# One decoder layer on eight cores: heads in doubles on halves of the array, NSA quads first

## The diff under test

Two quads form a pair, one on each half. The base is the same for all stages: quad A of the pair has its queries and keys on rows 0 to 63 of the array and its values on columns 0 to 63, quad B on 64 to 127. A double is the same branch and the same two heads of both quads. The weights of q, out, gate and up, and down are laid out so that the two column halves of the array make different output columns of the same contraction tile, in the two halves (partitions) of one PSUM bank. No sum over halves is left, and the fold matmuls become transposes, or fall away. The order of the quads is turned around: NSA first, group B last. Gate and up columns of one 512-wide block lie side by side in one bank. The residual rows, the final gains and the output are held as 128 partitions of 1024.

```diff
-QUAD_ORDER = list(range(NSA_QUADS, QUADS)) + list(range(NSA_QUADS))
-
-NSA_ITEMS = [("s", 0), ("s", 1), ("c", 0), ("w", 0), ("c", 1), ("w", 1)]
-SWA_ITEMS = [("b", 0), ("b", 1)]
-ITEMS = [(q, b, pair) for q in QUAD_ORDER for b, pair in (NSA_ITEMS if q < NSA_QUADS else SWA_ITEMS)]
-N_ITEMS = len(ITEMS)
+PAIRS = [(0, 1), (2, 3), (4, 6), (5, 7)]
 N_SWA = 2 * (QUADS - NSA_QUADS)
-LAST_ITEM = {q: max(x for x, it in enumerate(ITEMS) if it[0] == q) for q in range(QUADS)}
-
-MASK_LAG, EXP_LAG, SCALE_LAG, TURN_LAG, COPY_LAG, VALUE_LAG, QUAD_LAG = range(1, 8)
-PROBS = 5
-QUAD_ENDS = {x + QUAD_LAG: q for q, x in LAST_ITEM.items()}
-ATT_STEPS = max(QUAD_ENDS) + 1
-
-
-VECS = [("g_mix", KT), ("g_ffn", KT), ("b_kv", KV_TILES), ("b_q", 4 * QUADS), ("pos", 2 * CMP_LEN),
+NSA_PAIRS = 2
+GROUPS = [(k, pair) for k in range(len(PAIRS)) for pair in range(2)]
+DOUBLES = [(k, branch, pair) for k, pair in GROUPS for branch in ("scw" if k < NSA_PAIRS else "b")]
+N_DOUBLES = len(DOUBLES)
+N_ITEMS = 2 * N_DOUBLES
+GROUP_OF = [GROUPS.index((k, pair)) for k, _, pair in DOUBLES]
+FIRST_Y = [GROUP_OF.index(g) for g in range(len(GROUPS))]
+LAST_Y = [max(y for y in range(N_DOUBLES) if GROUP_OF[y] == g) for g in range(len(GROUPS))]
+
+SCALE_LAG, TURN_LAG, COPY_LAG, VALUE_LAG, END_LAG = 1, 2, 2, 3, 4
+PROBS = 6
+GROUP_ENDS = {LAST_Y[g] + END_LAG: g for g in range(len(GROUPS))}
+ATT_STEPS = N_DOUBLES + END_LAG
...
-    x, last, todo = 0, 0, [(half, q) for q in QUAD_ORDER for half in range(2)]
+    for part in range(8):
+        unit("q", 0, part)
+        if part == 1:
+            steps.extend([("compressed", 0), ("turn_hidden", 1)])
+        if part == 3:
+            steps.append(("compressed", 1))
+    steps.append(("q_scale", 0))
+    for part in range(8):
+        unit("q", 1, part)
+        if part == 0:
+            unit("gate", 0)
+            steps.append(("gate_scale", 0))
+        if part == 1:
+            steps.append(("q_turn", 0))
+        if part == 2:
+            steps.append(("gate_fold", 0))
+    steps.extend([("q_scale", 1), ("q_turn", 1)])
+
+    todo = list(range(KT))
+    x = 0
     while todo:
         if x < ATT_STEPS:
             steps.append(("attend", x))
-        half, q = todo[0]
-        ready = LAST_ITEM[q] + QUAD_LAG + 1
-        if x >= ready and x - last >= (2 if x < N_ITEMS else 1) or x >= ATT_STEPS:
-            last = x
-            unit("out", *todo.pop(0))
-            if len(todo) == 1:
-                steps.append(("x2", 0))
+        u = todo[0]
+        if x > LAST_Y[u // 2] + END_LAG or x >= ATT_STEPS:
+            unit("out", todo.pop(0))
         x += 1
-    steps.extend([("x2", 1), ("x2_turn", 0), ("x2_turn", 1)])
+    steps.extend([("x2", 0), ("x2", 1), ("x2_turn", 0), ("x2_turn", 1)])
...
-PROB_PLACES = [RING + 11, RING + 12]
+PROB_PLACES = [RING + 11 + i for i in range(4)]
...
-           V_PLACES[0]: step_at("q_fold", 3) + 2, V_PLACES[1]: step_at("q_fold", 3) + 3,
-           **{place: step_at("attend", LAST_ITEM[2 * i + 1] + MASK_LAG) + 2 for i, place in enumerate(BIAS_PLACES)},
-           **{place: step_at("attend", N_ITEMS - 1 + VALUE_LAG) + 2 + i for i, place in enumerate(PROB_PLACES)}}
+           V_PLACES[0]: step_at("q_turn", 1) + 2, V_PLACES[1]: step_at("q_turn", 1) + 2.1,
+           **{place: step_at("attend", LAST_Y[1 + 2 * i] + 1) + 2 for i, place in enumerate(BIAS_PLACES)},
+           **{place: step_at("attend", ATT_STEPS - 1) + 2 + 0.1 * i for i, place in enumerate(PROB_PLACES)}}
...
+            def copy_turned(y):
+                _, tiles = keys_of(y)
+                for x in (2 * y, 2 * y + 1):
+                    act.wait_ge(turned, x + 1)
+                    if y >= 2:
+
+                        act.wait_ge(valued, y - 1)
+                    bank = banks[PROB_BANK[x % 2]]
+                    if tiles[0][1] == P:
+                        full = P * sum(1 for _, n in tiles if n == P)
+                        done = nc.scalar.activation(prob_t[:, x % 4, 0:full], bank[:, 0:full], ACT.Copy)
+                    for t, n in tiles:
+                        if n < P:
+                            done = nc.scalar.activation(prob_t[0:n, x % 4, P * t:P * (t + 1)],
+                                                        bank[0:n, P * t:P * (t + 1)], ACT.Copy)
+                    done.then_inc(copied, 1)
...
+            def mask_of(y):
+                k, branch, pair = DOUBLES[y]
+                n, _ = keys_of(y)
+                for x in (2 * y, 2 * y + 1):
+                    i = 2 * (PAIRS[k][x % 2] % NSA_QUADS) + pair
+                    tab = {"s": bias, "w": bias, "c": bias_c, "b": bias_b}[branch][:, i, :]
+                    start = negsink[:, i:i + 1] if branch == "b" else 3e38
+                    dve.wait_ge(masks_added, bias_ready(x))
+                    dve.wait_ge(scored, x + 1)
+                    if x >= PROBS:
+
+                        dve.wait_ge(turned, x - PROBS + 1)
+                    nc.vector.tensor_tensor_reduce(prob[:, x % PROBS, 0:n], banks[SCORE_BANK[x % 2]][:, 0:n], tab,
+                                                   -SCALE, start, ALU.add, ALU.min, stat_min[:, x:x + 1])\
+                      .then_inc(masked, 1)
...
+            def wide_unit(w, lhs, dsts, first, last, half_done):
+
+                for c in range(4):
+                    dst = banks[dsts[c // 2]][OWN * (c % 2):OWN * (c % 2 + 1), :]
+                    done = mm(dst, lhs, slot(("w", w))[:, BANK * c:BANK * (c + 1)], first, last)
+                    if last and c == 1:
+                        done.then_inc(half_done, 1)
+                return done
...
+            def out_unit(w, t):
+
+                if t == 0:
+                    pe.wait_ge(gates_made, 1)
+                pe.wait_ge(o_made, t // 2 + 1)
+                wide_unit(w, o_t[:, t, :], OUT_BANK, t == 0, t == KT - 1, out_first).then_inc(unit_done, 1)
...
+            def ff_unit(w, b, part):
                 if part == 0:
                     if b >= 2:
-                        pe.wait_ge(up_out if up else gate_out, b - 1)
-                    elif b == 0:
-                        pe.wait_ge(x2_made, 4)
-                    else:
-                        pe.wait_ge(x2_squared, up + 1)
-                if b == 0 and up == 0:
-                    pe.wait_ge(x2_scaled, 1 + part // 2)
-                rows = slot(("w", w)).rearrange("p (k c) -> p k c", k=UNIT_KT)
-                for i in range(UNIT_KT):
-                    side = OWN * (i % 2)
-                    done = mm(banks[ff_bank(b, up)][side:side + OWN, :], x2_g[:, UNIT_KT * part + i, :], rows[:, i, :],
-                              part == 0 and i < 2, part == 3 and i >= 2)
+                        pe.wait_ge(rows_out, b - 1)
+                if b == 0:
+                    pe.wait_ge(x2_scaled, 1 + part // 4)
+                rows = slot(("w", w)).rearrange("p (k c) -> p k c", k=2)
+                for i in range(2):
+                    for side in range(2):
+                        done = mm(banks[FF_BANK[b % 2]][OWN * side:OWN * (side + 1), :], x2_g[:, 2 * part + i, :],
+                                  rows[:, i, BANK * side:BANK * (side + 1)], part == 0 and i == 0, part == 7 and i == 1)
                 done.then_inc(unit_done, 1)
...
+            def score(y):
+                k, branch, pair = DOUBLES[y]
+                n, _ = keys_of(y)
+                if y == 0:
                     pe.wait_ge(kv_biased, KV_TILES)
-                    pe.wait_ge(q_made, QUADS)
+                    pe.wait_ge(q_made, 2)
+
                     pe.wait_ge(v_copied, len(V_TILES))
                     pe.wait_ge(cmp_copied, 2)
-                if branch == "c":
-                    pe.wait_ge(cmp_copied, 2)
-                if x >= 2:
-
-                    pe.wait_ge(masked, x - 1)
-                mm(banks[SCORE_BANK[x % 2]][:, 0:n], q_t[rows, place_of(q), P * pair:P * (pair + 1)], keys, True, True).then_inc(scored, 1)
-
-            def turn_probs(x):
-                _, tiles = keys_of(x)
-                pe.wait_ge(scaled, x + 1)
-                if x >= 1:
-
-                    pe.wait_ge(copied, x)
+                for side in range(2):
+                    rows, q = slice(HEAD_DIM * side, HEAD_DIM * (side + 1)), PAIRS[k][side]
+                    keys = {"s": lambda: k_t[rows, 0, q // 2, :], "w": lambda: k_t[rows, 1, q // 2, :],
+                            "c": lambda: kc_t[rows, N_CMP * q:N_CMP * (q + 1)], "b": lambda: kb_t[rows, :]}[branch]()
+                    if y and side == 0:
+
+                        pe.wait_ge(masked, 2 * y)
+                    mm(banks[SCORE_BANK[side]][:, 0:n], q_t[rows, k, P * pair:P * (pair + 1)], keys, True, True)\
+                        .then_inc(scored, 1)
...
+            def turn_probs(y):
+                _, tiles = keys_of(y)
+                for x in (2 * y, 2 * y + 1):
+                    pe.wait_ge(scaled, x + 1)
+                    if y >= 1:
+
+                        pe.wait_ge(copied, x - 1)
```

(151 more changed lines are left out.)

408 lines of the change are left out of this document (136 added, 272 removed).

## What the kernel has to compute

```python
h = rms_norm(x, norm_mix)
proj = h @ w_in + b_in            # q, six k/v sets and gates of group A; q, k, v of group B
# group A (NSA): 16 heads, 4 kv heads; compressed (31 keys), selected and window (512 keys) branches
# n_sel = all 8 blocks, so "selected" is causal attention over all 512 keys
o_a = gate_c * attn(q, compress(k_c), compress(v_c)) \
    + gate_s * attn(q, k_s, v_s) + gate_w * attn(q, k_w, v_w)
# group B (SWA): 16 heads, 2 kv heads, window 128, one sink logit per head
o_b = sink_attn(q_b, k_b, v_b)    # T5 bias is added to every logit of both groups
x = x + concat(o_a, o_b) @ w_out
h = rms_norm(x, norm_ffn)
x = x + (silu(h @ w_gate) * (h @ w_up)) @ w_down     # D_FF = 5632
return rms_norm(x, norm_final)
```

## Baseline

| what | us |
|---|---|
| median of the runs | 705.6 |
| profiled execution, its own time | 704.63 |
| span of its slowest core (core 1) | 702.9 |
| TensorE matmuls busy | 584.8 (83%) |
| VectorE busy | 150.4 (21%) |
| ScalarE busy | 125.7 (18%) |
| DMA, mean over the span | 287 GB/s, 201.79 MB |
| granted clock, die 0 and die 1 | 0.969, 0.976 |

### Its profile

How to read it: one execution, slowest core, us unless ns; L and a number is a source line. 1 busy time by engine, 2 the same in 40 slices (tenths; PEclk the granted TensorE clock), 3 DMA queues, 4 the chain that set the end, 5 groups by cost and what they waited for, 6 DMA issues and landing times.

```text
span 702.9 us, 6657 instructions; the slowest of 8 cores (696.6 to 702.9 us)
## 1 busy us (share of the span) xinstructions
PE 584.8 (83%) x2752; PEld 298.7 (42%) x2752; DVE 150.4 (21%) x299; ACT 125.7 (18%) x244; POOL 15.9 (2%) x28
## 2 busy tenths in 40 slices
PE   2999799999998999999999997667667865766654
PEld 1788588888654345555343332122212211111111
DVE  3655622664013233322100000000000000000003
ACT  4443222213212333330300100000000100000002
POOL 0000000003050000000000000000000000000000
PEclk9999989999999599999999999999999999999999
DMA  8978336439799999959999999999999999999981
GB/s 233 336 251 265 105 119 188 173 51 308 200 292 345 344 345 344 292 198 331 339 341 344 345 319 342 341 349 343 329 342 339 347 344 322 348 343 342 345 266 37
DMA packets 31018, 201.79 MB, mean 287 GB/s; under 512 B 3355, under 2 KB 4379, under 8 KB 8908
## 3 DMA queue, kind: packets, MB, share of 16 engines
q1 hardware_dynamic: 30988, 201.36, 86.7%
HBM read 200.77 MB, written 0.58 MB: 286 GB/s over the span
## 4 chain that ended last, share of the span: by engine, by line
PE 54%; DMA 39%; DVE 3%; ACT 2%; issue 1%; SPq 0%; DVEq 0%; ACTq 0%
PE bank L1115 52%; DMA raw<-w_down 10%; DMA raw_x<-w_down 9%; DMA raw_x<-w_ff 5%; DMA raw_kv_c<-w_down 5%; DMA raw_bias<-w_ff 5%; DMA raw<-w_ff 5%; PE bank L1263 2%; DVE w_lo L883 1%; DMA raw<-x_t 1%; ACT w_hi L694 1%; DVE v_t L921 0%; PE bank L1315 0%; DVE x_lo L905 0%; ACT x_hi L708 0%
## 5 line engine op out<-in xcount | busy, mean ns | idle before, releaser
L1115 PE MATMUL bank<-x_lo,w_hi 128*128 128x512 f32 (+1 forms) x224 | 86.6, 387 | 18.1 <-DVE w_lo L916 13.2
L1115 PE MATMUL bank<-raw,x_g 128*64 128x512 f32 x344 | 81.7, 608 | 18.1 <-DMA raw<-w_ff 18.1
L1115 PE MATMUL bank<-x_hi,w_lo 128*128 128x512 f32 (+1 forms) x224 | 85.2, 381 | 0.0
L1115 PE MATMUL bank<-x_hi,w_hi 128*128 128x512 f32 (+1 forms) x224 | 85.0, 379 | 0.0
L1115 PE MATMUL bank<-raw,h_act 128*64 128x512 f32 x168 | 43.1, 636 | 21.4 <-DMA raw<-w_down 21.4
L1115 PEld LDWEIGHTS bank<-x_lo,w_hi 128*128 128x128 f32 x224 | 43.2, 193 | 27.4 <-DVE w_lo L916 13.2
L1115 PEld LDWEIGHTS bank<-raw,x_g 128*64 128x64 f32 x344 | 22.8, 137 | 69.9 <-issue 36.9
L1115 PEld LDWEIGHTS bank<-x_hi,w_lo 128*128 128x128 f32 x224 | 43.3, 193 | 8.0 <-issue 0.2
L1115 PEld LDWEIGHTS bank<-x_hi,w_hi 128*128 128x128 f32 x224 | 43.2, 193 | 8.0
L883 DVE TENSOR_TENSOR w_lo<-raw,w_hi 128x1536 fp32r<-128x1536 f32 (+1 forms) x17 | 28.3, 1664 | 61.2 <-ACT w_hi L694 61.2
L694 ACT ACTIVATE w_hi<-raw 128x1536 fp32r<-128x1536 f32 (+1 forms) x17 | 24.0, 1411 | 89.9 <-PE bank L1115 88.7
(11 more groups left out here) (192 smaller groups left out, 625.3 us busy)
## 6 DMA issues: line engine op xcount, KB each, us to landing
raw<-w_ff SPq DMA_DIRECT2D x43, 1024.0 KB, 32.5
raw<-w_down SPq DMA_DIRECT2D x21, 1024.0 KB, 34.1
raw<-w_q SPq DMA_DIRECT2D x11, 1024.0 KB, 10.5
raw<-w_kv SPq DMA_DIRECT2D x14, 768.0 KB, 17.1
raw<-w_out SPq DMA_DIRECT2D x10, 1024.0 KB, 29.3
raw_v<-w_ff SPq DMA_DIRECT2D x9, 1024.0 KB, 33.1
raw_bias<-w_ff SPq DMA_DIRECT2D x8, 1024.0 KB, 29.2
raw_parts<-w_ff SPq DMA_DIRECT2D x8, 1024.0 KB, 26.9
```

The source lines that it names most:

```text
L1115: return nc.tensor.matmul(dst, lhs, rhs, start=start, stop=stop, skip_group_check=True)
```

## Forecast, written ahead of the run

The prediction took the weight stream to set the end, with TensorE mattering only where late consumers leave no free buffer. Hole 5, tail 2.5 and load 1.5 us off 705.6 gave 696.6 us; it predicted 696.5 us, range 690 to 704.

## On the chip

Change in run time: -2.5%.

The kernel after takes 0.9748 of the time of the kernel before (95% interval 0.9731 to 0.9765), which is 17.8 us off 705.6 us; its median is 687.84 us.

The account below looks back on a forecast made before the run.

Parts of the forecast that it names:

- The weight stream sets the end: From 315 to 685 us: DMA at a 0.99 share and 336 GB/s, while TensorE needs only 284 of 370 us.
- only its hole between 285 and 315 us can be closed: Before the backlog: the stream falls to 233 GB/s for want of free buffers, 9 us of transfer lost.
- Attention and out projection end 12 to 15 us earlier: Attention and out projection, 99 us before, were to end 12 to 15 us earlier, q folds that fall away included.
- saving of a third: In attention: a double of items was estimated to cost about two thirds of two single items.
- The hole gives 5 us of its 9 back: At 285 to 315 us: 5 of 9 us regained, as NSA first makes the first out units later.
- The tail gives 2.5 us: From the last down matmuls to the last scaling, 690.54 to 698.6 us: fewer adds, folds and squares, about 2.5 us less.
- Half a megabyte less to load is 1.5 us: Residual rows loaded once and not twice: 0.5 MB less, 1.5 us at 336 GB/s.
- The fold matmuls that fell away in the feed-forward: In the feed-forward: the folds lie beside waiting transfers, so dropping them was to bring nothing.

## Afterwards

### Why the forecast had the direction right and the gain too small

The main cause of the 17.8 us is that the scores of two quads run side by side on the row halves of TensorE. That does two things at once: it takes TensorE time out of attention, and it shortens the stretch at the start of attention in which the granted clock stands at 0.50 (1.2 GHz). From 220 to 260 us the clock was 0.91 to 1.00 over the eight cores, where the kernel before had 0.74 to 0.79. Attention and out projection then end at 295 us and not at 324 us, their weights free the buffers in time, and the weight stream, which sets the end, loses its hole of 9 us. With nothing but the two scores of a double (the same branch and heads of two quads) set apart, transposes between them, 11 us of the gain were gone (ratio to the kernel before 0.9927, in place of 0.9765). With the value products set apart instead, nothing was lost (0.9776), though that edit undid only half of their side by side (1.58 us where the kernel after takes 1.09). With scores, transposes and values of the two quads one after the other the kernel took 717.15 us where the kernel before took 709.9. With that and group B first again, so that only the new layout and the tail were left, it took 707.0 us, and the hole was there (218 GB/s from 285 to 315 us); with group B first and the scores side by side it took 696.4 us, without a hole.

The forecast step by step, each as it was made and then what came of it:

- The weight stream sets the end, and only its hole between 285 and 315 us can be closed: right. The stream ran at 335 GB/s there after the change, against 233.
- Attention and out projection end 12 to 15 us earlier: too small by half. A pair of 64-row scores of 512 keys took 1.13 us, as long as one alone had taken (1.12 us), so this was no saving of a third but of a half. Sixteen such scores became eight pairs, 9 us, and the value products shrank as much (16 records in 1.09 us, as 8 had taken). The rest is the clock, which the estimate left at what it was: 220 to 250 us had cost the kernel before 10 us (10 x (0.21 + 0.50 + 0.32), from the granted clock in these three windows). By this estimate the three make 28 of the 29 us.

```profile
220.00:230.00 10.00, 7.70 (x39) 4.35 (x38) 5.70 (x30) 4.78 (x20) 0.00 (x0) 0.79 1.01 352
230.00:240.00 10.00, 10.00 (x23) 3.80 (x24) 2.76 (x13) 3.32 (x16) 0.00 (x0) 0.50 1.00 339
240.00:250.00 10.00, 10.00 (x34) 3.64 (x34) 3.34 (x13) 3.08 (x13) 0.00 (x0) 0.68 1.01 348
```

- The hole gives 5 us of its 9 back, because NSA first makes the first out units late: this is the step that failed. The first out unit started at 241.7 us, before at 241.6, and all 9 us came back. The gain of this term was 4 us larger than forecast, the largest single miss. The reasoning was not empty: in the kernel before, with the order alone turned around, the first out unit came at 263.9 us and the time rose by 14 us. In the kernel after with the sides of each double one after the other it came at 266.3 us. So it is the work side by side, with the higher clock that goes with it, that took the delay away. With the order turned back in the kernel after, the out projection ended at 294.9 us, also without a hole.
- The tail gives 2.5 us: it gave 4.2. The computing part gave 2.9, about as forecast. The forecast left out the writing of the output, 3.0 us in place of 4.3, now from 128 partitions of 1024 and not from 64 of 2048.
- Half a megabyte less to load is 1.5 us: in keeping with the sum, not run by itself. Hole 9 + load 1.5 + tail 4.2 = 14.7 of the 15.8 us between the traces; 1 us stays open. So of the 8.8 us between the forecast sum of 696.6 us and 687.8 us, 4 are the hole, 1.7 the tail, 1 is open, and 2 are the scatter by which the traces fall short of the ratio.

Is it the longer work or the clock that brings the hole back? The run with the scores apart tells it in part, since its cores differ in nothing else. All did the longer work. The core with a clock of 0.87 from 220 to 260 us ended its out projection at 304.9 us, 10 us later than in the kernel after; half of these 10 us is clock (40 x 0.13 = 5 us). Its stream idled for only 4 us, and it took 682.0 us in all. The core at 0.59 ended it at 317.0 us, with 262 GB/s from 260 to 310 us and 700.0 us. So TensorE's lead over the stream covered the longer work and 5 us of slow clock all but 4 us, and 11 us more of slow clock (40 x 0.28) made most of the hole. The 18 us between the two cores are flattered: seven cores in a hole left more of the memory to the eighth, which made up its 4 us at 377 and 424 GB/s. What the longer work would do at full clock was not run.

What the order of the quads brings within the kernel after stays open between 0 and 6 us (3 us by the means). The fold matmuls that fell away in the feed-forward lay beside waiting transfers; that they brought nothing was argued, not run.

### What to carry to other kernels

When a transfer stream sets the end, look for the stretch in which it runs dry, and judge a change of TensorE's work by when it frees the buffers, not by its own microseconds. Contractions of 64 rows belong in pairs on the two row halves: here the second cost nothing, while with single ones the clock of the slowest core stayed at half for 40 us. Estimate with the granted clock of the stretch as one of the terms, since a change of shape can move it, and don't judge one half of a change (here the order, +14 us alone) without the other.

### What the runs showed of the hardware

At the start of attention the granted clock fell on nearly every core, and what the doubles changed is how soon it came back. Ahead of the fall the kernel after and the run with both sides in single file are alike: from 220 to 226 us TensorE, waiting for the first minima, was busy for about 2.5 of 6 us on the slowest core of either. Single file first:

```profile
220.00:226.00 6.00, 2.45 (x13) 1.31 (x14) 2.67 (x11) 2.41 (x8) 0.00 (x0) 1.00 1.01 343
```

```profile
220.00:226.00 6.00, 2.55 (x14) 1.35 (x16) 2.77 (x11) 2.41 (x9) 0.00 (x0) 1.00 0.99 331
```

In single file the clock then went to 0.50 on all eight cores and came back between 241 and 268 us. In the kernel after it stayed at 1.00 on two cores, and on the six on which it fell it was back by 231 us. Once it had fallen it did not follow the busy share: in single file TensorE was busy for all of 230 to 260 us and stood at 0.50 (1.2 GHz); in the kernel after it was busy for 9.15 of 10 us and ran at 1.00 (2.4 GHz). Windows of 10 us, single file first:

```profile
220.00:230.00 10.00, 6.45 (x23) 2.80 (x24) 4.65 (x16) 3.47 (x11) 0.00 (x0) 0.86 1.00 332
230.00:240.00 10.00, 10.00 (x29) 5.49 (x28) 3.96 (x16) 3.72 (x10) 0.00 (x0) 0.50 1.00 333
```

```profile
220.00:230.00 10.00, 5.68 (x29) 2.61 (x29) 6.14 (x22) 4.91 (x15) 0.00 (x0) 1.00 1.01 334
230.00:240.00 10.00, 9.15 (x88) 5.98 (x87) 7.79 (x32) 7.75 (x25) 0.00 (x0) 1.00 1.00 351
```

What differs from 226 us on is that in single file the scores use half of the rows at a time and the products of the two sides stand one after the other. Setting the scores alone apart was enough for most of it (0.56 to 0.62 on seven cores, 0.87 on one), setting the values alone apart was not (0.96 to 1.00). The scores side by side are not the whole of it: with group B first and its scores of 192 keys at the start, also side by side, the clock was 0.79 to 0.83. Whether the half-filled rows or the transposes between the scores are what counts was not run by itself. The Trainium skill, page "TensorE: Matmul & The Clock Gate", section "Part 1: The HAM clock gate (the "warmup" mystery)", says that the hardware sets the clock by "how busy the PE has been recently". By that rule, read on the busy time that the profile shows, single file should have had the higher clock; it had the lower one for over 30 us without a gap, and the measurement decides. (A low clock stretches the same work, so the busy share alone is no evidence; that it stayed low at 10.00 of 10 us is.) The same section calls the number of slow matmuls at the start of a kernel "run-variable"; the traces show a like scatter in the middle of one, from core to core, with one core of eight at 0.87 and the others at 0.56 to 0.62 from 220 to 260 us, in one execution of the run with the scores apart.

The row halves overlapped fully: four records of 64 rows by 512 columns in 1.13 us, two in 1.12 us. In the Trainium skill the section "Part 3: Packing small matmuls — row/col tiling" of the page "TensorE: Matmul & The Clock Gate" says that matmuls on different row groups run concurrently, a few nanoseconds apart, and the trace agrees.

```profile
256.98 1.12 PE L1115 MATMUL bank<-k_t,q_t 64*128 64x512 f32 x2
```

```profile
243.59 1.13 PE L1062 MATMUL bank<-k_t,q_t 64*128 64x512 f32 x4
```
